# Starting the projections of a hybrid mLSTM / sparse-attention step before all of x has arrived

## The diff under test

The order and the form of the work in the opening are changed.

- The first group's weights are loaded in four blocks of 128 columns instead of four blocks of rows; the first comes between x blocks 2 and 3, the other three and the gate columns after all of x.
- TensorE transposes blocks 0 to 2, then begins q_m with third 0 of the first two column blocks; the transposes of blocks 3 to 8 stand inside its first three tiles, one block after every fourth matmul.
- The first six tiles go third by third over two column blocks.
- The gate products move behind the fourth tile. The gate weights are 32 columns wide; four token blocks are multiplied at once into four 32-row strips of one bank.
- ScalarE takes the gates out in strips (eight operations of 256 columns instead of six of 512), and the forget rows are moved to partition 0 by a DMA.

```diff
 def weights_in(g):
-    return 16 * sum(2 * KC if GROUPS[m][0] in ("q_n", "z_n") else 4 for m in range(g % 2, g + 1, 2))
+    return 16 * sum(2 * KC if GROUPS[m][0] in ("q_n", "z_n") else 4 if m else 3 for m in range(g % 2, g + 1, 2))
+
+
+def column_tile(u, third):
+
+    return 2 * third + u if u < 2 else 3 * u + third
...
         ig, fp, ge, fl = (VV[0:MH, n * T:(n + 1) * T] for n in range(4))
         gm_m, gb, ga, gt = (GM[0:MH, n * T:(n + 1) * T] for n in range(4))
-        gt_rows = VV[MROW_G:MROW_G + 3 * NH, 0:T]
+        raw_rows, gt_rows = VV[0:2 * MH, 0:T], VV[32:64, 0:T]
         ztmp = KTR[:, 0:1024].rearrange("p (s x) -> p s x", s=2)
...
         rm, dmat, qi, ki, wt, an = (MT[:, o + n * 512:o + (n + 1) * 512] for n in range(6))
         o += 6 * 512
         ct = MT[:, o:o + 2 * MH * (MD + 1)].rearrange("p (s h d) -> p s h d", s=2, h=MH)
-        wmisc = MT[:, T:T + KC * P].rearrange("p (k c) -> p k c", k=KC)
+        wmisc = MT[:, T:T + KC * 32].rearrange("p (k c) -> p k c", k=KC)
         g4 = MT[:, T + 1024:T + 2048]
         gmask = MT[0:MH, T + 2048:T + 3072]
...
                                  w[:, 2 * q:2 * q + 2, c0:c0 + width]).then_inc(w_in_s[g % 2], 16)
             load_x(0)
-            sp.dma_start(ident, I["consts"][:, K_ID:K_ID + P]).then_inc(consts_in, 16)
+            sp.dma_start(ident, I["consts"][:, K_ID:K_ID + P]).then_inc(x_in[0], 16)
             load_x(1)
             load_x(2)
-            sp.wait_ge(zeros_ready, 3)
-            for row, c0, width in ((MROW_I, C_I, 2 * MH), (MROW_G, C_G, 3 * NH)):
-                sp.dma_start(wmisc[:, :, row:row + width], w[:, :, c0:c0 + width]).then_inc(wmisc_in, 16)
+            w0 = wr[:, 0, :].rearrange("p (k c) -> p k c", k=KC)
+            sp.dma_start(w0[:, :, 0:P], w[:, :, 0:P]).then_inc(w_first, 16)
             for i in range(3, NT + 1):
                 load_x(i)
+            for u in range(1, 4):
+                sp.dma_start(w0[:, :, u * P:(u + 1) * P], w[:, :, u * P:(u + 1) * P]).then_inc(w_in_s[0], 16)
+            for row, c0, width in ((0, C_I, 2 * MH), (2 * MH, C_G, 3 * NH)):
+                sp.dma_start(wmisc[:, :, row:row + width], w[:, :, c0:c0 + width]).then_inc(wmisc_in, 16)
             sp.dma_start(cst[:, K_CAUSAL:K_END], I["consts"][:, K_CAUSAL:K_END]).then_inc(rest_in, 16)
             sp.dma_start(table[:, :].rearrange("o (b n) -> o b n", b=SB), I["page_table"].rearrange("(o b) n -> o b n", o=1)).then_inc(rest_in, 16)
-            load_w(0)
             load_w(1)
+            sp.wait_ge(gate_rows, 1)
+            sp.dma_start(fp, raw_rows[MH:2 * MH, :]).then_inc(wmisc_in, 16)
             def store_sample(k):
-                n = 2 if k == 0 else first_tile(k - 1) + NT
                 r = sample_rows(k)
                 m = SLOTS.index(k) % 2
-                sp.wait_ge(evac_act, evacuated(n, "act"))
+                if k == 0:
+                    sp.wait_ge(gate_rows, 2)
+                else:
+                    sp.wait_ge(evac_act, evacuated(first_tile(k - 1) + NT, "act"))
                 sp.dma_start(US[k, 0:r, :], stage_s[0:r, m, :]).then_inc(stored_s[m], 16)
...
             nc.gpsimd.memset(eps_col, EPS).then_inc(zeros_ready, 1)
             nc.gpsimd.memset(lns_col, LNS).then_inc(zeros_ready, 1)
-            nc.gpsimd.memset(wmisc, 0.0).then_inc(zeros_ready, 1)
+            nc.gpsimd.memset(stage_s[0:NS, 0, :], 0.0).then_inc(zeros_ready, 1)
             nc.gpsimd.memset(g4, 0.0).then_inc(zeros_ready, 1)
             nc.gpsimd.memset(dec_rows, 0.0).then_inc(zeros_ready, 1)
             nc.gpsimd.memset(raw[:, :, 0:3], 0.0).then_inc(zeros_ready, 1)
             link(nc.gpsimd.memset(gmask, 1.0))
             nc.gpsimd.memset(gmask.rearrange("p (c t) -> p c t", t=P)[:, :, 0:1], 0.0).then_inc(zeros_ready, 1)
-            pool.wait_ge(wmisc_in, 2 * 16)
-            nc.gpsimd.tensor_copy(wmisc[:, :, MROW_F:MROW_F + MH], wmisc[:, :, MROW_I + MH:MROW_I + 2 * MH]).then_inc(zeros_ready, 1)
-
             pool.wait_ge(gcols_ready, 3)
             nc.gpsimd.memset(vv[:, :, :, MD:MD + 1], 1.0).then_inc(zeros_ready, 1)
-            pool.wait_ge(masks_ready, 1)
+            pool.wait_ge(xt_ready, NT + 2)
             nc.gpsimd.memset(ones_c, 1.0)
             nc.gpsimd.memset(kc_bd, 0.0)
             nc.gpsimd.memset(vct_bd, 0.0).then_inc(blocks_zeroed, 1)
...
             act.wait_ge(zeros_ready, ZEROS)
-            for half in range(2):
-                act.wait_ge(proj_done, half + 1)
-                t = slice(half * 512, half * 512 + 512)
-                b = bank(4 + half)
-                nc.scalar.activation(ig[:, t], b[MROW_I:MROW_I + MH, :], ACT.Copy)
-                nc.scalar.activation(fp[:, t], b[MROW_F:MROW_F + MH, :], ACT.Copy)
-                nc.scalar.activation(gt_rows[:, t], b[MROW_G:MROW_G + 3 * NH, :], ACT.Tanh, scale=0.5)\
-                    .then_inc(evac_act, 1)
-            evac_sample(2, 0)
-
             def take_third(u, third):
-                n = first_tile(u // 4) + 3 * (u % 4)
-                act.wait_ge(proj_done, n + third + 1)
-                b, t = bank(4 + (n + third) % 4), third * THIRD
+                n = column_tile(u, third)
+                act.wait_ge(proj_done, n + 1)
+                b, t = bank(4 + n % 4), third * THIRD
                 w = min(THIRD, T - t)
                 ins = nc.scalar.activation(raw[:, u % 2, 3 + t:3 + t + w], b[:, 0:w], ACT.Copy)
                 if third == 2:
                     ins = nc.scalar.activation(sqk[:, u, :], b[:, w:THIRD], ACT.Copy)
                 ins.then_inc(evac_act, 1)
+            for third in range(2):
+                for u in range(2 - third):
+                    take_third(u, third)
+            act.wait_ge(gate_done, 1)
+            by_bank = lambda x: x.rearrange("p (b x) -> p b x", b=2)[:, :, 0:P]
+            by_tile = lambda x, j: x.rearrange("p (b j t) -> p b j t", b=2, j=4)[:, :, j, :]
+            for j in range(4):
+                nc.scalar.activation(by_tile(raw_rows, j), by_bank(bank(0, 2)[32 * j:32 * j + 2 * MH, :]), ACT.Copy)
+            for j in range(4):
+                ins = nc.scalar.activation(by_tile(gt_rows, j), by_bank(bank(0, 2)[32 * j:32 * j + 32, :]), ACT.Tanh, scale=0.5)
+            ins.then_inc(gate_rows, 1)
+            act.wait_ge(gate_done, 2)
+            for n, c in enumerate((MROW_I, MROW_F)):
+                nc.scalar.activation(stage_s[0:NS, 0, c:c + MH], bank(2)[0:NS, n * MH:(n + 1) * MH], ACT.Copy)
+            nc.scalar.activation(stage_s[0:NS, 0, MROW_G:MROW_G + 3 * NH], bank(2)[0:NS, 2 * MH:32], ACT.Copy).then_inc(gate_rows, 1)
+            take_third(1, 1)
+
             act.wait_ge(gates_in, 1)
             link(nc.scalar.activation(ge, ge, ACT.Exp))
             nc.scalar.activation(fl, ge, ACT.Ln, bias=1.0).then_inc(gates_exp, 1)
-            take_third(0, 0)
             act.wait_ge(gates_in, 2)
             nc.scalar.activation(g4[64:64 + MH, :], gm_m, ACT.Exp, scale=-1.0)
-            take_third(0, 1)
+            take_third(0, 2)
             act.wait_ge(gates_in, 3)
             nc.scalar.activation(rw[32:32 + MH, :], gt, ACT.Exp)
             act.wait_ge(gates_in, 4)
             nc.scalar.activation(g4[32:32 + MH, :], ge, ACT.Exp, bias=lns_col[0:MH, :])
             nc.scalar.activation(dec_rows[0:MH, :], wkc[0:MH, :], ACT.Exp).then_inc(gates_exp, 1)
-            take_third(0, 2)
+            take_third(1, 2)
             act.wait_ge(gates_exp, 2)
...
                     turn_in(i - 1)
             turn_in(NT)
             dve.wait_ge(rest_in, 2 * 16)
-            dve.wait_ge(consts_in, 16)
-            nc.vector.tensor_copy(masks[:, :], cst[:, 0:K_MT]).then_inc(masks_ready, 1)
-
-
-            dve.wait_ge(evac_act, 2)
+            nc.vector.tensor_copy(masks[:, :], cst[:, 0:K_MT]).then_inc(xt_ready, 1)
+
+
+            dve.wait_ge(gate_rows, 1)
             dve.wait_ge(zeros_ready, ZEROS)
             dve.wait_ge(params_in, 5 * 16)
             link(nc.vector.tensor_scalar(ig, ig, bias_i[0:MH, :], None, op0=ALU.add))
+            dve.wait_ge(wmisc_in, 3 * 16)
             link(nc.vector.tensor_scalar(fp, fp, bias_f[0:MH, :], None, op0=ALU.add))
             nc.vector.scalar_tensor_tensor(ge, fp, -1.0, fp, op0=ALU.mult, op1=ALU.min).then_inc(gates_in, 1)
             dve.wait_ge(gates_exp, 1)
...
         @block.tensor
         def _(pe):
             mm = nc.tensor.matmul
-            pe.wait_ge(consts_in, 16)
-
-            def gate_rows(i):
-
-                pe.wait_ge(xt_ready, i + 1)
-                if i == 0:
-                    pe.wait_ge(zeros_ready, ZEROS)
-                for k in range(KC):
-                    ins = mm(bank(4 + i // 4)[:, i % 4 * P:(i % 4 + 1) * P], wmisc[:, k, :], xt[:, k, i * P:(i + 1) * P],
-                             start=k == 0, stop=k == KC - 1)
-                if i % 4 == 3:
-                    ins.then_inc(proj_done, 1)
-
-            for i in range(NT + 1):
+
+            def turn_x(i):
+
```

(84 more changed lines are left out.)

## The program it belongs to

```python
def project(x, g_pre, w_in, pos):
    u = rmsnorm(x, g_pre) @ w_in
    q_m, k_m, v_m, o_m, z_m, i_m, f_m, q_n, kvc, kvs, kvw, g_n, z_n = jnp.split(u, cuts, axis=-1)
    ...

def mlstm_group(q_m, k_m, v_m, o_m, i_m, f_m, ...):
    qk, new_buf = causal_conv(jnp.concatenate([q_m, k_m], axis=-1), conv_buf, w_conv, b_conv)
    qk = jax.nn.silu(qk)
    ig = (i_m + b_igate).astype(jnp.float32)
    fl = jax.nn.log_sigmoid((f_m + b_fgate).astype(jnp.float32))
    h, C, n, m = mlstm_chunked(q, k, v, ig, fl, C0, n0, m0)
    ...
```

## Baseline

| | |
|---|---|
| median of 3 runs | 1069.85 us (1068.9 to 1069.88) |
| the profiled execution's own time | 1074.71 us |
| span of the profiled execution | 1072.9 us |
| TensorE matmul busy (PE) | 1039.1 us, 97% of the span |
| VectorE busy | 474.0 us, 44% |
| ScalarE busy | 334.8 us, 31% |
| chain that ended last, share of TensorE | 89% |
| PE busy in the first 1/40 of the span | 6 tenths |

### One profiled run, no edit

One profiled execution on the slowest core, in us unless ns is written; L12 is line 12 of the kernel. 1 busy time (PEld: TensorE's weight loads), 2 busy tenths in 40 slices (PEclk: granted clock), 3 DMA queues, 4 the chain that ended last, 5 costly groups with the idle time before them and its releaser, 6 DMA issues.

```text
span 1072.9 us, 14761 instructions
## 1 busy us (share of the span) xinstructions
PE 1039.1 (97%) x5449; PEld 629.8 (59%) x5449; DVE 474.0 (44%) x1042; ACT 334.8 (31%) x816; POOL 69.3 (6%) x174
## 2 busy tenths in 40 slices
PE   6999999999999999999999999999999899899997
PEld 6766654444445555588675455666656788445443
DVE  5644451000112222232426887777776456353542
ACT  6321110000001111111104677666766532121121
POOL 1000000000000001112001010100200420000000
PEclk9999999999999999999999999999999999999999
DMA  8402020020403131152102300000020668533512
GB/s 297 206 2 79 0 79 1 14 87 4 78 1 101 20 90 51 35 129 60 52 1 64 94 2 1 2 2 1 8 73 1 167 174 238 162 118 107 169 40 84
DMA packets 83165, 77.49 MB, mean 72 GB/s; under 512 B 28354, under 2 KB 67566, under 8 KB 83030
## 3 DMA queue, kind: packets, MB, share of 16 engines
q1 hardware_dynamic: 71478, 61.82, 19.2%
q10 hardware_dynamic: 11616, 14.74, 4.8%
HBM read 66.59 MB, written 14.10 MB: 75 GB/s over the span
## 4 chain that ended last, share of the span: by engine, by line
PE 89%; DVE 3%; DMA 3%; ACT 2%; issue 2%; SPq 1%; POOL 1%; DVEq 0%; ACTq 0%; POOLq 0%
PE PS L2163 28%; PE PS L2156 16%; PE PS L2405 9%; PE PS L2219 7%; PE PS L2238 6%; PE PS L2251 6%; PE PS L2092 2%; PE PS L1963 1%; PE PS L2078 1%; PE PS L2225 1%; DMA WR<-in_w_out 1%; PE PS L2434 1%; PE PS L1975 1%; DMA out_s_C<-GM 1%; PE PS L2161 1%
## 5 line engine op out<-in xcount | busy, mean ns | idle before, releaser
L2163 PE MATMUL PS<-WR,XT 128*128 128x512 f32 (+1 forms) x768 | 306.9, 557 | 0.0
L2163 PEld LDWEIGHTS PS<-WR,XT 128*128 128x128 f32 x768 | 144.0, 190 | 147.7 <-issue 144.6
L2156 PE MATMUL PS<-XT,WR 128*128 128x352 f32 x576 | 172.7, 460 | 0.0
L2156 PEld LDWEIGHTS PS<-XT,WR 128*128 128x128 f32 x576 | 108.5, 190 | 58.9 <-issue 0.4
L1635 DVE TENSOR_REDUCE XT<-PS 128x1 f32<-128x640 f32 (+7 forms) x128 | 84.4, 701 | 27.7 <-PE PS L2225 27.2
L2219 PE MATMUL PS<-KTR,XT 64*128 64x512 f32 (+3 forms) x352 | 79.1, 507 | 0.4 <-ACT XT L1189 0.2
L1189 ACT ACTIVATE XT<-PS,XT 128x640 f32<-128x640 f32 (+7 forms) x96 | 66.8, 702 | 8.7 <-DVE XT L1635 8.6
L2238 PE MATMUL PS<-cst,XT 128*128 128x128 f32 x396 | 62.3, 281 | 4.3 <-DVE XT L1646 3.2
L2405 PE MATMUL PS<-WR,KT 128*128 128x512 f32 x128 | 61.7, 604 | 2.0 <-DMA WR<-in_w_out 2.0
L2405 PE MATMUL PS<-WR,QT 128*128 128x512 f32 x128 | 61.2, 599 | 0.0
L1646 DVE TENSOR_SCALAR XT<-XT,small 128x640 f32<-128x640 f32 (+7 forms) x96 | 53.8, 560 | 3.5
(11 more groups left out here) (470 smaller groups left out, 1226.4 us busy)
## 6 DMA issues: line engine op xcount, KB each, us to landing
WR<-in_w_in SPq DMA_DIRECT2D x24, 512.0 KB, 8.0
WR<-in_cache_kv_cmp SPq DMA_DIRECT2D x56, 128.0 KB, 2.5
MT<-row_factors ACTq DMA_DIRECT2D x16, 256.0 KB, 7.2
WR<-in_w_in SPq DMA_DIRECT2D x32, 128.0 KB, 3.2
QN<-in_cache_kv_win SPq DMA_DIRECT2D x8, 512.0 KB, 5.9
out_s_kv_win<-in_cache_kv_win SPq DMA_DIRECT2D x1, 4064.0 KB
out_y_prompt<-MT ACTq DMA_DIRECT2D x7, 512.0 KB, 2.9
XT<-in_x_prompt ACTq DMA_DIRECT2D x6, 512.0 KB, 4.2
```

The lines of the kernel that those rows point to most:

```text
L2156: ins = mm(b[:, 0:THIRD], w[:, k, r // 3 * P:(r // 3 + 1) * P], xt[:, k, r % 3 * THIRD:(r % 3 + 1) * THIRD], **f)
L2163: ins = mm(b[:, 0:width], xt[:, k, r * P:(r + 1) * P], w[:, k, :], **f)
```

## Measured

New time over old: 0.9966, so close to no change.

The changed kernel takes 1068.1 us (median of 20 executions, 1063.55 to 1071.74) against 1070.87 us for the kernel before (20 executions, 1068.74 to 1075.06) in the same comparison: a ratio of 0.9966, with a 95% interval of 0.9953 to 0.9978, or 2.4 to 5.0 us less. The direction was forecast, the size was not: 1063 was the forecast and 1057 to 1067.5 its range.

The account below looks back on a forecast made before the run. TensorE was taken to bound the opening: 15.5 start, 5.0 transposes, 57.0 tiles, 4.5 gates, 1.5 slow start, 1.5 bank wait and 1 late weights end q_m near 86, not 93.1, giving 1063 us, between 1057 and 1067.5.

Parts of the forecast that it names:

- the sum for the opening: Opening on TensorE: first-tile start plus its work and waits, ending q_m near 86 us instead of 93.1, about 7 less.
- end of q_m: When the twelve q_m tiles finish on TensorE: near 86 us, against 93.1 in the kernel before.
- start of the first tile: When q_m begins, needing three blocks in XT: 15.5 us, a round of 2.66 after 12.5.
- transposes of six blocks: TensorE's remaining six x-block transposes, counted after the first tile's start: 5.0 us.
- twelve tiles at full pace: TensorE's twelve q_m tiles, 4.75 us each in the kernel before: 57.0 us.
- slow first tile: Allowance for TensorE's slow start, from the first sixteen gate records taking 3.17 us and the next 1.79: 1.5 us.
- gates: Gate products as four 32-column tiles at once, 2 x 1.96 us for eight blocks: with the sample about 4.5.
- late weights: Column blocks of weights in the opening may land late: 1 us added.
- wait at the tenth tile: Tenth q_m tile wants its bank near 69 us, evacuated behind the gate chain ending near 70: 1.5 us added.
- The help expected from moving the small gate loads: Opening loads: the tiny gate loads no longer delay x, which helps a little; no size given.
- the weights' 512-byte pieces: Opening weight loads: in the slower case these pieces delay x; part of about 1073 us.
- The way to a slower kernel that it named: Weight pieces delay x and gate chain holds PSUM banks and convolution buffers 10 us longer: about 1073 us; slower, chance 0.06.

## Afterwards

### Why the prediction had the direction and mis-sized the gain

**The main cause.** The kernel became 2.4 to 5.0 us faster mainly because the gate products shrank: 64 matmuls in four 32-column strips at once take 3.67 us, and with the sample's product 4.2, where 128-column tiles took about 18. With the strips alone, and all of x transposed first as before, q_m ended at 88.92 us; with the early start too at 88.37; in the kernel before at 93.1. With the same strips one after another (11 us) q_m ended at 95.70, and the gain was gone. So starting q_m at 16.72 us, instead of going on only when all of x is in XT (26.07 without the early start), was worth little: 0.55 us as the two profiles stand, 1.9 by an estimate that allows for x's second block landing earlier in the one without it (VectorE's first move into XT at 9.83 us against 11.17), and 1.1 us in the times at one clock (4.2 us under the kernel before with the strips alone, 5.3 with both). The early start gives back most of what it brings: TensorE does the transposes of blocks 3 to 8 between matmuls (5.3 us) instead of while it waits for VectorE, runs the first four matmuls at half pace (2.7 us lost), and is held up by the gate chain that now begins later (2.0 us).

**The step that failed: the sum for the opening.** The forecast put the end of q_m at 86, 7 us earlier than before; it came at 88.37, 4.7 earlier. Its terms beside what the trace has:

| term, us | forecast | measured |
|---|---|---|
| start of the first tile | 15.5 | 16.72 |
| transposes of six blocks | 5.0 | 5.3 |
| twelve tiles at full pace | 57.0 | 57.4 |
| slow first tile | 1.5 | 2.7 |
| gates | 4.5 | 4.2 |
| late weights | 1.0 | 0 |
| wait at the tenth tile | 1.5 | 2.0 |
| end of q_m | 86.0 | 88.4 |

- The start. It was put one round of TensorE's, 2.66 us, behind the start of the first gate product of before (12.52 and 2.66 give 15.2; the forecast wrote 15.5). But VectorE sets it: from 10.05 to 16.68 it works almost without a break on three blocks (scaling 0.75, turning in 1.3 each) and the parameters, and it begins when the second block of x has landed. The help expected from moving the small gate loads did not show; that block landed at 8.3 us (8.0 before). In two executions of variants with the same opening it landed at 7.1 and 7.9, and the first tile started at 15.65 and 16.35, so up to 1.1 of the 1.2 us missed here can be this execution's.
- The slow first tile. The first four matmuls took 5.06 us, the next four 2.37. The forecast took over from the kernel before a loss of 1.4 us, seen on its 128-column products. There TensorE had gone from transposes straight into gate products; here it waited 1.51, 0.55 and 1.38 us between the blocks and came to the first tile at the slow pace. With 25 filler transposes in these waits the four matmuls took 2.6 us, but the next tile then waited 1.1 us for its weights: in the changed kernel the last column block landed at 24.2 us, 2.0 ahead of that tile, and with the fillers at 23.8, when TensorE stood waiting for it.
- The wait at the tenth tile. The mechanism was named, and it took 2.04 us. With the gates one tile earlier it was gone, and q_m ended at 85.03, of which 1.07 us is an earlier first tile in that execution.

**A step that was missing: the granted clock behind the opening.** The forecast let the gain pass to the end, and it does. At 490 us the chain is still 4.7 us ahead of the kernel before, 4.2 with the strips alone, 8.1 with the gates one tile earlier, and 2.6 behind it with the strips one after another: each time what q_m's end had. And at an equal mean clock of 0.995 the changed kernel is 5.3 us faster than the kernel before (6 and 7 executions). But its mean clock is 0.9926, that of the kernel before 0.9954, and at 0.6 us for each 0.001 that returns about 1.8 us. So the means differ by 3.5 us, and the ratio says 2.4 to 5.0. In the profiled execution of the kernel before the clock is lowered in 580 to 600, 850 to 860 and 930 to 940 us, in the attention and after it; in that of the changed one in the first two; in a second one of the kernel before in 850 to 860 alone. Why the changed kernel's executions have the lower mean is open: nothing in these stretches was edited, and ten executions each of the strips alone and of filler matmuls have low means too, 0.9932 and 0.9924.

**What the forecast had right.** From the first tile on TensorE bounds the opening and carries its gain to the end; the strips run four at once; the weights' 512-byte pieces do not hold x up (its last prompt block landed at 18.6 us, 18.8 before). The way to a slower kernel that it named (banks and convolution buffers held for 10 us) came to 2 us.

The Trainium skill, "TensorE: Matmul & The Clock Gate", section "Part 1: The HAM clock gate", tells of two levels, 1.2 and 2.4 GHz, of which activity releases the upper one. The trace agrees, with 5.06 us against 2.37 for four matmuls of the same shape, and 2.63 after the fillers. In "Part 4: PE-mode transpose" the same page of the Trainium skill says that transposes do not count as work for this in the way matmuls do. Here the measurement decides otherwise: with float32 transposes alone ahead of them, eight transposes fell from 1.94 to 1.09 us.

### What to carry to other kernels

Price each part of a change against the other part alone: early work is worth only what the engine would have waited, and here most of that wait was already used by transposes. When the bounding engine starts sooner, look for who paces the first start (VectorE here), for the pace at which it starts after waiting, and for the chain that starts later in exchange. And where executions spread with the granted clock by more than the effect, compare at equal clock or on the chain, before looking for lost work. Two profiles are compared only after seeing whether their first transfers landed alike: here a block of x landed 2.2 us earlier in one of them, and that moved its opening by an estimated 1.3 us.

### What was not expected of the hardware

- Small matmuls in four strips: 64 of them took 3.7 us where neighbours go to different strips, and 11 us where eight in a row go to the same one. The order of the two loops makes the difference.
- The granted clock of the profile reads 1.00 from the start to 20 us, while transposes and matmuls there run at half the pace of later ones. There the durations tell the level, and the column does not. In the version that transposes all of x first the column does show it, with 0.50 from 24 to 28 us.
- A mean granted clock of 0.9926 against 0.9954 is about 1.8 us in 1,070, a third of what the change gained at equal clock.
